# Epsilon as a constant column of the x tile, and token tiles 2 to 5 brought in one at a time

## What was changed

The x tile in SBUF gets a wider row, and its column 1024 is set once to 32 * sqrt(1e-6). The sum of squares is taken over 1025 columns with a scale of 1/32, so that it comes out as mean square plus epsilon; VectorE's small operation per tile (`x_scale`) is gone, and GpSimd waits for ScalarE directly. The parts of tokens 256 to 767 are halved: four parts of 128 tokens, each with its own transposes, its own moves to `xT` and its own four gate products. The order of gates, moves and mean squares on the engines is rewritten to suit, the counts of `warm` change, and VectorE now moves part 0 ahead of its cast of weight slot 0. Where the parts behind these are named, only their numbers shift by two.

```diff
-PARTS = [(0, 256, 0, 2), (256, 256, 2, 2), (512, 256, 4, 2), (768, 256, 6, 2), (1024, 512, 8, 4), (1536, 512, 12, 4),
-         (SEQ, NS, 16, 1)]
+PARTS = [(0, 256, 0, 2), (256, 128, 2, 1), (384, 128, 3, 1), (512, 128, 4, 1), (640, 128, 5, 1), (768, 256, 6, 2),
+         (1024, 512, 8, 4), (1536, 512, 12, 4), (SEQ, NS, 16, 1)]
...
-        xf = at("xf", r2, [128, 8, D], F32)
+        xf = at("xf", r2, [128, 8, D + 8], F32)
...
 # TensorE
-            warm(28)
+            warm(26)
             x_transposes(0)
             warm(8)
             gate(0, 0)
-            warm(10)
+            warm(5)
             x_transposes(1)
+            warm(2)
+            x_transposes(2)
+            gate(0, 1)
+            gate(0, 2)
             gate(1, 0)
-            gate(0, 1)
             gate(1, 1)
-            x_transposes(2)
-            pe.wait_ge(act_sg, 2)
-            warm(3)
+            gate(1, 2)
+            x_transposes(3)
+            gate(0, 3)
+            x_transposes(4)
+            gate(1, 3)
             gate(2, 0)
-            gate(0, 2)
-            gate(1, 2)
-            gate(2, 1)
-            gate(2, 2)
-            gate(3, 0)
-            x_transposes(3)
-            gate(3, 1)
-            gate(3, 2)
-            gate(0, 3)
-            gate(1, 3)
-            x_transposes(4)
-            gate(2, 3)
-            gate(3, 3)
             gate(0, 4)
             gate(1, 4)
+            for p in range(1, 5):
+                gate(2, p)
+            for p in range(3):
+                gate(3, p)
             x_transposes(5)
-            gate(2, 4)
+            gate(3, 3)
             gate(3, 4)
+            gate(0, 5)
+            gate(1, 5)
+            gate(2, 5)
+            x_transposes(6)
+            gate(3, 5)
+            gate(0, 6)
+            gate(1, 6)
+            x_transposes(7)
+            gate(2, 6)
+            gate(3, 6)
...
 # ScalarE
-                act.activation(out=junk[0:P, :], in_=xf[0:P, t % 8, :], func=AF.Square,
+                act.activation(out=junk[0:P, :], in_=xf[0:P, t % 8, 0:D + 1], func=AF.Square, scale=1.0 / 32,
                                accum_out=xss[0:P, t:t + 1]).then_inc(act_ss, 1)
...
             gate(0, 0)
             x_out(1)
+            x_out(2)
+            gate(0, 1)
+            gate(0, 2)
             mean_square(4)
+            gate(1, 0)
             mean_square(5)
-            gate(1, 0)
-            gate(0, 1)
             gate(1, 1)
-            x_out(2)
+            x_out(3)
+            gate(1, 2)
+            gate(0, 3)
+            x_out(4)
+            gate(1, 3)
             gate(2, 0)
-            gate(0, 2)
+            gate(0, 4)
+            gate(1, 4)
+            gate(2, 1)
             mean_square(6)
-            gate(1, 2)
+            gate(2, 2)
             mean_square(7)
-            gate(2, 1)
+            gate(2, 3)
             mean_square(8)
-            gate(2, 2)
+            gate(2, 4)
             mean_square(9)
             gate(3, 0)
             mean_square(10)
-            x_out(3)
             gate(3, 1)
             mean_square(11)
             gate(3, 2)
+            x_out(5)
+            gate(3, 3)
             mean_square(12)
-            gate(0, 3)
+            gate(3, 4)
+            gate(0, 5)
             mean_square(13)
-            gate(1, 3)
-            x_out(4)
-            gate(2, 3)
+            gate(1, 5)
+            gate(2, 5)
+            x_out(6)
+            gate(3, 5)
             mean_square(14)
-            gate(3, 3)
             mean_square(15)
-            gate(0, 4)
+            gate(0, 6)
             mean_square(16)
-            gate(1, 4)
-            x_out(5)
+            gate(1, 6)
+            x_out(7)
...
 # VectorE
-            def x_scale(t):
-                P = tile_of(t)[1]
-                dve.wait_ge(act_ss, t + 1)
-                dve.tensor_scalar(out=xms[0:P, t:t + 1], in0=xss[0:P, t:t + 1], scalar1=1.0 / D, scalar2=EPS,
-                                  op0=ALU.mult, op1=ALU.add).then_inc(dve_ms, 1)
...
-            for t in range(2):
-                x_scale(t)
-                x_apply(t)
+            x_apply(0)
+            x_apply(1)
+            x_out(0)
             weight_cast(0)
-            x_out(0)
-            for t in (2, 3):
-                x_scale(t)
-                x_apply(t)
+            x_apply(2)
+            x_apply(3)
+            x_out(1)
+            x_out(2)
             weight_cast(1)
-            x_out(1)
-            for t in (4, 5):
-                x_scale(t)
-                x_apply(t)
+            x_apply(4)
+            x_out(3)
+            x_apply(5)
             weight_cast(2)
-            x_out(2)
+            x_out(4)
             weight_cast(3)
-            for t in (6, 7):
-                x_scale(t)
-                x_apply(t)
-            x_out(3)
+            x_apply(6)
+            x_apply(7)
+            x_out(5)
...
 # GpSimd
             pool.memset(mhalf[:], -0.5)
+            pool.memset(xf[:, :, D:D + 1], 32 * EPS ** 0.5)
...
-                pool.wait_ge(dve_ms, t + 1)
-                power(xr[0:P, t:t + 1], xms[0:P, t:t + 1], P, 1, pool_x)
+                pool.wait_ge(act_ss, t + 1)
+                power(xr[0:P, t:t + 1], xss[0:P, t:t + 1], P, 1, pool_x)
```

More of the change, by code:

```diff
@@ L55 @@
 CHUNKS = {(1, 3): 0, (2, 2): 1, (3, 0): 2, (3, 3): 3, (4, 2): 4, (5, 0): 5, (5, 3): 6, (6, 2): 7}
-PARTS = [(0, 256, 0, 2), (256, 256, 2, 2), (512, 256, 4, 2), (768, 256, 6, 2), (1024, 512, 8, 4), (1536, 512, 12, 4),
-         (SEQ, NS, 16, 1)]
-G_ORDER = [(0, 0), (1, 0), (0, 1), (1, 1), (2, 0), (0, 2), (1, 2), (2, 1), (2, 2), (3, 0), (3, 1), (3, 2), (0, 3), (1, 3),
-           (2, 3), (3, 3), (0, 4), (1, 4), (2, 4), (3, 4), (0, 5), (1, 5), (0, 6), (1, 6), (2, 5), (3, 5), (2, 6), (3, 6)]
+PARTS = [(0, 256, 0, 2), (256, 128, 2, 1), (384, 128, 3, 1), (512, 128, 4, 1), (640, 128, 5, 1), (768, 256, 6, 2),
+         (1024, 512, 8, 4), (1536, 512, 12, 4), (SEQ, NS, 16, 1)]
+G_ORDER = [(0, 0), (0, 1), (0, 2), (1, 0), (1, 1), (1, 2), (0, 3), (1, 3), (2, 0), (0, 4), (1, 4), (2, 1), (2, 2),
+           (2, 3), (2, 4), (3, 0), (3, 1), (3, 2), (3, 3), (3, 4), (0, 5), (1, 5), (2, 5), (3, 5), (0, 6), (1, 6),
+           (2, 6), (3, 6), (0, 7), (1, 7), (0, 8), (1, 8), (2, 7), (3, 7), (2, 8), (3, 8)]
 def x_count(c2, u):
@@ L156, in build_program @@
         yt = new("yt", [128, 2, 8, 128], BF16)
-        smx = new("smx", [128, 51])
+        smx = new("smx", [128, 34])
         smv = new("smv", [128, 17 * 12 + 17 * 2 + 34])
@@ L186, in build_program @@
         xh = at("xh", tb, [128, 4, D], BF16)
-        junk = at("junk", tb + 8192, [128, D], BF16)
+        junk = at("junk", tb + 8192, [128, D + 1], BF16)
         th = at("th", tb, [128, 2, 2, 256], F32)
@@ L210, in build_program @@
         ng, alg, alb, blg, blb, ws00, bs0 = (vec[:, 8 * i:8 * i + 8] for i in range(7))
-        xss, xms, xr = smx[:, 0:17], smx[:, 17:34], smx[:, 34:51]
+        xss, xr = smx[:, 0:17], smx[:, 17:34]
         vbn = smv[:, 0:204].rearrange("p (t k) -> p t k", k=12)
@@ L282, in build_program @@
         dve_c = sem("dve_c")
-        dve_ms = sem("dve_ms")
         dve_xh = sem("dve_xh")
@@ L339, in x_transposes @@
                 col, n, t0, nt = PARTS[p]
-                if nt == 2:
+                if nt <= 2:
                     bk = bf16_of(pairs.take(pe, ("xt", p, 0), act_xt, p + 1, dve_xt, p + 1))
@@ L357, in x_transposes_sample @@
             def x_transposes_sample():
-                bk = bf16_of(pairs.take(pe, "xts", act_xt, 7))
+                bk = bf16_of(pairs.take(pe, "xts", act_xt, 9))
                 pe.wait_ge(dve_xh, 17)
@@ L379, in gate @@
                     pe.wait_ge(act_xt, p + 1)
-                    if p < 6:
+                    if p < 8:
                         pe.wait_ge(dve_xt, p + 1)
@@ L545, in _ @@
             gate(0, 0)
-            warm(10)
+            warm(5)
             x_transposes(1)
+            warm(2)
+            x_transposes(2)
+            gate(0, 1)
+            gate(0, 2)
             gate(1, 0)
-            gate(0, 1)
             gate(1, 1)
-            x_transposes(2)
-            pe.wait_ge(act_sg, 2)
-            warm(3)
-            gate(2, 0)
-            gate(0, 2)
-            gate(1, 2)
-            gate(2, 1)
-            gate(2, 2)
-            gate(3, 0)
-            x_transposes(3)
-            gate(3, 1)
-            gate(3, 2)
-            gate(0, 3)
-            gate(1, 3)
-            x_transposes(4)
-            gate(2, 3)
-            gate(3, 3)
+            gate(1, 2)
[3 more added lines that the diff above has]
+            gate(1, 3)
+            gate(2, 0)
             gate(0, 4)
             gate(1, 4)
+            for p in range(1, 5):
+                gate(2, p)
+            for p in range(3):
+                gate(3, p)
             x_transposes(5)
-            gate(2, 4)
+            gate(3, 3)
             gate(3, 4)
+            gate(0, 5)
[8 more added lines that the diff above has]
+            gate(3, 6)
```

(44 more changed lines are left out.)

## The program it belongs to

```python
EPS = 1e-6
def _rmsnorm(x, g):
    y = x * rsqrt(mean(x * x, axis=-1) + EPS)
    return y * g

h = _rmsnorm(x, norm_g)                 # x: (2048 + 16 tokens per core, 1024)
z = h @ w_in                            # (1024, 6144)
a_val, a_gl, a_gate, b_u, b_v, b_gate = split(z)
a_out = silu(layernorm(conv31(a_val * sigmoid(a_gl)))) * silu(a_gate)
b_out = b_u * spatial_gate(layernorm(b_v)) * silu(b_gate)
y = _rmsnorm(x + concat(a_out, b_out) @ w_out, final_g)
```

## Baseline

| what | value |
|---|---|
| time, median of 3 runs | 519.79 us (518.3 to 617.96) |
| the profiled execution's own time | 520.61 us |
| its span, slowest core | 519.1 us |
| TensorE (PE) busy | 503.5 us, 97% |
| VectorE (DVE) busy | 300.8 us, 58% |
| ScalarE (ACT) busy | 176.4 us, 34% |
| GpSimd (POOL) busy | 90.9 us, 18% |
| chain that ended last: TensorE's share | 89% |

### Profiler output for the unedited kernel

The page is one execution under the profiler, slowest core; times in us unless marked ns, Lnnn a source line. Parts: engine busy times, 40 slices in busy tenths (PEclk is TensorE's granted clock), DMA queues, the critical chain, the costliest instruction groups (busy, mean ns, idle before and its releaser), DMA issues.

```text
span 519.1 us, 9202 instructions; the slowest of 8 cores (515.9 to 519.1 us)
## 1 busy us (share of the span) xinstructions
PE 503.5 (97%) x3306; PEld 287.7 (55%) x3339; DVE 300.8 (58%) x638; ACT 176.4 (34%) x257; POOL 90.9 (18%) x121
## 2 busy tenths in 40 slices
PE   8899999999999999999999999999999999999995
PEld 3589545666767766655544454455454444444443
DVE  1545437124585699867588787776675333434534
ACT  4568642111111111144243645547441011111112
POOL 2114211018044080031122200020100000001000
PEclk9899999999999999999999999999999999999999
DMA  7996979908345281450012669969222655535652
GB/s 233 324 326 165 201 187 128 182 10 148 45 83 83 32 141 25 80 86 13 1 52 35 93 89 195 125 90 154 42 41 43 209 153 143 144 131 146 186 160 82
DMA packets 49808, 62.39 MB, mean 120 GB/s; under 512 B 36059, under 2 KB 36491, under 8 KB 49219
## 3 DMA queue, kind: packets, MB, share of 16 engines
q1 hardware_dynamic: 43843, 45.25, 33.7%
q0 software_dynamic: 5632, 16.25, 20.8%
q10 hardware_dynamic: 288, 0.29, 0.2%
HBM read 60.16 MB, written 11.13 MB: 137 GB/s over the span
## 4 chain that ended last, share of the span: by engine, by line
PE 89%; DMA 3%; ACT 2%; issue 2%; DVE 2%; SPq 0%; POOL 0%; POOLq 0%; DVEq 0%; ACTq 0%
PE pp L369 28%; PE pp L414 21%; PE pp L525 20%; PE pp L454 11%; PE pp L428 4%; DMA s_wst<-w_in 2%; PE pp L353 1%; DMA s_yt<-s_Y 1%; ACT s_Y L708 1%; PE pp L479 1%; PE pp L537 1%; PE pp L335 1%; PE pp L407 0%; ACT s_sl L719 0%; PE pp L508 0%
## 5 line engine op out<-in xcount | busy, mean ns | idle before, releaser
L369 PE MATMUL pp<-s_xT,s_ring 128*128 128x512 bf16 (+2 forms) x1069 | 174.6, 318 | 5.3 <-DVE s_xT L871 2.3
L369 PEld LDWEIGHTS pp<-s_xT,s_ring 128*128 128x128 bf16 x1088 | 93.2, 98 | 81.7 <-issue 5.6
L414 PE MATMUL pp<-s_ring,s_xT 128*128 128x512 bf16 x384 | 85.0, 379 | 0.0
L414 PEld LDWEIGHTS pp<-s_ring,s_xT 128*128 128x128 bf16 x384 | 54.1, 144 | 26.1
L525 PE MATMUL pp<-s_WO,s_mixA 128*128 128x512 bf16 x232 | 55.9, 379 | 0.5 <-issue 0.2
L525 PE MATMUL pp<-s_WO,s_mixB 128*128 128x512 bf16 x237 | 56.2, 379 | 0.2
L652 ACT ACTIVATE s_th<-pp 128x512 f32<-128x512 f32 x32 | 19.1, 598 | 108.7 <-PE pp L414 108.7
L892 DVE SCALAR_TENSOR_TENSOR s_X<-s_th,pp 128x256 bf16<-128x256 f32 x64 | 24.0, 416 | 48.9 <-ACT s_th L652 48.9
L751 ACT ACTIVATE s_yjunk<-s_yb 128x1024 bf16<-128x1024 f32 (+1 forms) x16 | 16.9, 1057 | 89.7 <-DVE s_yb L1085 89.7
L906 DVE TENSOR_SCALAR s_T<-s_Wl,s_M 128x384 bf16<-128x384 bf16 x128 | 41.4, 398 | 0.0
L1289 POOL TENSOR_SCALAR s_rowsf<-s_X 32x2048 f32<-32x2048 bf16 x6 | 32.2, 5372 | 48.0 <-DVE s_aS L887 47.6
(11 more groups left out here) (136 smaller groups left out, 513.7 us busy)
## 6 DMA issues: line engine op xcount, KB each, us to landing
s_xf<-x SPq DMA_DIRECT2D x16, 512.0 KB, 14.9
s_ring<-w_in POOLq DMA_DIRECT2D x16, 512.0 KB, 6.8
s_yb<-x SPq DMA_DIRECT2D x16, 512.0 KB, 5.3
y<-s_yb SPq DMA_DIRECT2D x15, 512.0 KB, 3.8
s_wst<-w_in SPq DMA_DIRECT2D x4, 1024.0 KB, 17.5
s_WO<-w_out POOLq DMA_DIRECT2D x8, 512.0 KB, 9.0
s_vW<-w_in POOLq DMA_DIRECT2D x4, 512.0 KB, 9.6
s_st<-st SPq DMA_DIRECT2D x4, 480.0 KB, 13.8
```

Source lines behind the costliest of these rows:

```text
L369: ins = pe.matmul(out=bk[:, j * 512:j * 512 + n], lhsT=ring[:, s, k, j * 128:(j + 1) * 128], rhs=xT[:, k, col:col + n], start=(k == 0), st ...
L414: ins = pe.matmul(out=bk[:, j * 512:(j + 1) * 512], lhsT=xT[:, k, 2 * u + j:SEQ:PH], rhs=w, start=(k == 0), stop=(k == 7))
```

## Timing with the edit

Change in run time: +0.55%.

| | before | changed |
|---|---|---|
| median of 6 runs | 518.66 us | 521.65 us |
| ratio of the runs | 1 | 1.0055, 95% interval 1.0045 to 1.0064 |
| spans of the 8 cores | 515.9 to 519.1 us | 518.4 to 520.7 us |
| first gate to the sample tokens' transposes, by core | 51.9 to 52.7 us, one core 53.5 | 55.20 to 55.23 us |
| from there to the end, by core | 449.4 to 450.4 us | 449.2 to 449.5 us |

The change makes the kernel 2.9 to 3.0 us slower, about 0.55%: little, and clear of the noise. The page before also shows an execution of 520.61 us, 2 us above that median.

What follows compares the result with a forecast made beforehand. TensorE, 97% busy, was taken to bound the kernel, with time to win only in the first 29 us. Minus 1.7 us plus about 3 was put at 0.5 to 1.5 us later: 520.5 us, range 517.5 to 523.5.

Steps and rivals of the forecast that it cites:

- The first gate starts 1.1 us earlier: At the first gate: VectorE's move of part 0, no longer behind the 1.23 us cast, lets it start about 1.1 us earlier.
- The slow first gate of 3.18 us may partly be saved: First gate's 16 matmuls took 3.18 us at granted clock 0.50 after idling; a shorter gap may save part, no size given.
- Fewer warm matmuls and single tiles bring TensorE ahead: Before 27 us: five warm matmuls fewer and tiles taken singly start tiles 2 and 3's transposes sooner; no separate size.
- A 128-column gate costs 0.95 us against 0.88, near 1 us in all: The 16 halved gates on TensorE: each costs about 0.95 us against 0.88 for half a 256-column gate, near 1 us lost.
- ScalarE becomes the limit: At the halved gates ScalarE needs about 1.5 us per gate, TensorE 0.95; waits 1.5 to 2.3, about 1 and 0.7 us.
- The sum: Whole kernel: minus 1.7 us won, plus about 3 us given back, so 0.5 to 1.5 us later.
- The terms given back: Losses at halved parts: near 1 us for gates, waits of 1.5 to 2.3, about 1 (tile 4) and 0.7 us (part 6).
- the 1.7 us of gains: First 27 us: earlier first gate, fewer warm matmuls, single tiles and shorter tile chains put TensorE 1 to 2.3 us ahead.
- Epsilon as a column: Each x tile's chain: dropping VectorE's operation shortens it by some 0.3 us, which counts only in the first tiles.

## Afterwards

### Why the prediction was right, and where its steps were wrong

**Outcome.** Forecast were 520.5 us, 0.5 to 1.5 us later than before, and a change within 2%. Measured were 521.65 us, 3.0 us above the 518.66 us of before (ratio 1.0055, 1.0045 to 1.0064). Direction, range and class held; the loss was two to six times what was forecast. That the forecast time lies only 1.15 us below the measured one is luck in part: it was counted from 519.79 us, 1.1 us above the median of six runs.

**The main cause: TensorE idle, waiting for ScalarE's moves into xT.** In the changed kernel it waits four times for a move of newly transposed x from PSUM, 0.61, 1.49, 1.37 and 1.02 us on the slowest core, 4.5 us together, and each within 0.25 us of that on the others; on the slowest core of before there is no such wait. Reordering alone, with every matmul, move and mean square kept, took the kernel from 521.65 to 519.35 us (ratio to before from 1.0055 to 1.0006, 0.9991 to 1.0021); covering just the waits of 1.37 and 1.02 us gave 519.72 us (ratio 1.0015). So 2.3 of the 3.0 us come from the order of the work. The rest, 0.64 us by the medians of that session and at most 1.1 us by the interval, is the net of the added work, the waits and stalls that remained, and the `warm` matmuls saved.

**The balance on one core.** Core 0 needs 52.54 us from the first gate to the sample tokens' transposes before, and 55.23 after: +2.69 us. Its timeline before, and the two ends of it in the changed kernel:

```profile
14.79 1.91 PE L369 MATMUL pp<-s_xT,s_ring 128*128 128x256 bf16 x16 [1.28 <-DVE s_xT L871]
...
19.77 0.61 PE L353 MATMUL pp<-s_ident,s_xh 128*128 128x128 bf16 x8 [0.45 <-DVE s_xh L856]
20.91 5.40 PE L369 MATMUL pp<-s_xT,s_ring 128*128 128x256 bf16 x48 [0.53 <-DVE s_ring L861]
...
67.33 0.35 PE L361 MATMUL pp<-s_ident,s_xh 16*128 16x16 bf16 x8
```

```profile
14.60 1.91 PE L369 MATMUL pp<-s_xT,s_ring 128*128 128x256 bf16 x16 [1.06 <-DVE s_ring L871]
...
69.83 0.35 PE L361 MATMUL pp<-s_ident,s_xh 16*128 16x16 bf16 x8
```

Waits for the moves add 4.5 us; 0.98 us of waits of before are gone (0.45 for a scaled tile, 0.53 for a cast); seven `warm` matmuls stand there instead of thirteen, and six at 512 columns are about 1.3 us; the halved gates cost 0.3 us. 4.5 - 0.98 - 1.3 + 0.3 = 2.5 us, near the 2.69.

**"The first gate starts 1.1 us earlier": wrong.** This was read from one core. There the cast waited for its load until 12.76 us, 1.5 us longer than part 0 lay ready (ScalarE began its own move of it at 11.26 us), and the move stood behind the cast. The gate needs both, so moving first gains only while part 0 is ready and the weights are not: on the other seven cores of before that was 0.5 us at most, and on four of them the weights were there first. In the changed kernel the gate waits 1.06 to 1.28 us for the cast on seven cores, and starts at 13.9 to 16.2 us (mean 14.89) where it had started at 14.1 to 16.7 (mean 14.91). With the old order of the two put back alone the kernel took 521.96 us (ratio 1.0052), the same as changed. When tile 1 and the weights land mostly sets that start.

**"The slow first gate of 3.18 us may partly be saved": no gain.** It belonged to one core of before (granted clock 0.50, the 1.2 GHz level, behind 2.32 us of waiting). The other seven had 1.91 us already, as all cores have after.

**"Fewer warm matmuls and single tiles bring TensorE ahead": right, 1.0 us.** From the first gate to the transposes of tile 4 it took 11.35 us on core 0 before and 10.38 us on the slowest core after.

**"A 128-column gate costs 0.95 us against 0.88, near 1 us in all": direction right, three times too large.** The price was taken from a row of 16 transposes, 1.06 us. A single matmul of 128 columns has a row of 0.22 us, and a row of 32, two gates, took 1.95 us: each further one adds 55.8 ns, so a gate among others takes 0.89 us. Half a 256-column gate takes 0.875 us (32 matmuls in 3.65 us, 48 in 5.40 us). That is 0.3 us over 16 gates. The Trainium skill, TensorE: Matmul & The Clock Gate, section "Wait — 56ns, not 53.3ns?", has a start-to-start time of 55.6 ns for 128 columns; this trace agrees with 55.8 ns.

**"ScalarE becomes the limit": the waits were right, ScalarE's pace explains one of them.** A wait of 1.5 to 2.3 us was forecast where part 5's move stands behind the mean squares, and was 1.37 us; ScalarE had been busy without a break since 35.6 us and reached that move 1.3 us after the transposes were done. About 1 us was forecast for tile 4's move, and it was 1.49; 0.7 us for part 6, and it was 1.02. The wait of 0.61 us for the moves of tiles 2 and 3 was missed. Ahead of these last three ScalarE itself stood idle, for 0.33, 1.19 and 0.94 us: there it is the length of one move, with too little queued on TensorE to cover it, and not ScalarE's load. Halving a move does not halve its time: four of 256 columns take 1.57 us on ScalarE, four of 128 take 1.14. The Trainium skill, ScalarE: Activation LUTs, section "What ACT_TABLE_LOAD costs", gives a fixed part of 186 ns and about 93 ns more for an operand such as the scale, beside 0.833 ns per element: an estimate of 386 ns for 128 columns and 492 ns for 256. The means of 375 and 496 ns in this trace agree.

**The sum: this step failed.** The terms given back were 1 + (1.5 to 2.3) + 1 + 0.7, 4.2 to 5.0 us, but the sum took "about 3". Measured they are 4.5 + 0.3 = 4.8 us: the terms were near in total, with errors that cancelled, and added up wrong. Less the 1.7 us of gains that would have been 2.5 to 3.3 us later, and it was 3.0. Of those gains the 1.1 us at the start did not exist; the stretch behind it made up for that by luck, since core 0 gained 0.98 + 1.3 = 2.3 us there and not 0.6.

**Epsilon as a column: no loss.** The prediction gave it 0.3 us off each tile's chain and no cost. By itself it gave 518.54 us (ratio 0.9992, 0.9979 to 1.0004); each tile's chain is 0.27 us shorter, and the square over 1025 columns takes the same 1.06 us.

### What to carry to other kernels

When a part is split to start its work sooner, count for each piece what the bound engine has queued between producing it (here the transposes) and needing it back (here the move from PSUM): where that is less than the move, the difference is bare idle time. An engine with a short busy share (ScalarE, 34%) can be the one that is waited for in one stretch; place what others wait for ahead of its fillers, and check what has moved behind them, since two of five reorderings here only put another wait in its place. A start that one core's trace shows may be set by loads that land otherwise on the next core or run: read all cores before counting a gain there.

### What the runs showed of the hardware that was not expected

- **Stalls at fixed places of TensorE's program.** Once the waits were covered, several cores showed stalls of 0.25 to 1.62 us that the profile puts to "issue". In the kernels with reordered gates all ten lay behind the 202nd matmul (3) or behind the 324th or 325th (7) of the core's program, in gates of 128 columns, while the DMA share was close to 1 (0.88 to 1.06 in the 2.5 us around each). None of the 16 cores with the order of gates and mean squares of the changed kernel shows one, though the same matmuls pass there. The two places are 123 matmuls apart, 246 instructions with their weight loads. The Trainium skill, Runtime: NRT & Kernel Launch, section "Instruction fetch mechanics", says that instructions are refilled in blocks of 256. That would fit, but no run here tried it, so the cause stays open.
- **The clock after a wait.** In the kernel where a weight cast stood ahead of tile 4's scaling, one core waited 2.11 us for tile 4, fell to a granted clock of 0.50 for a while and needed 2.3 us more for the stretch from the first gate to the sample tokens' transposes than the best core of the same run; another did the same behind 1.94 us; on a third a wait of 1.69 us was followed by a full clock throughout (stretch 54.14 us). In the changed kernel no core lost clock behind its waits of up to 1.49 us, and its stretches agree within 0.03 us. Ahead of the first gate it is otherwise: its slowest core waited 2.44 us for tile 1 and then had 0.50 from 12 to 15 us, where eight `warm` matmuls took 2.94 us and not the 1.90 us of another core; one core of before had 0.50 behind a wait of 1.46 us there.
